# Low parts of all weight tiles on VectorE, and the whole attention-query projection ahead of the column sums

**Profiler page.** How to read it: one execution, slowest core, us unless ns; L and a number is a source line. 1 busy time by engine, 2 the same in 40 slices (tenths; PEclk the granted TensorE clock), 3 DMA queues, 4 the chain that set the end, 5 groups by cost and what they waited for, 6 DMA issues and landing times.

```text
span 986.1 us, 10807 instructions; the slowest of 8 cores (976.5 to 986.1 us)
## 1 busy us (share of the span) xinstructions
PE 931.1 (94%) x4137; PEld 757.9 (77%) x4137; DVE 696.0 (71%) x722; ACT 455.3 (46%) x519; POOL 451.2 (46%) x265
## 2 busy tenths in 40 slices
PE   5799999999999999998999999998999999688997
PEld 3587788888888888876788888877787878566776
DVE  4996765766667666568866767488645546979996
ACT  6552333332333333336455655346524325667564
POOL 3122533434335335447678778844102313427451
PEclk9899999999999999999999999999999999999999
DMA  7025324223323424459664373234413428789993
GB/s 238 22 65 160 104 78 139 97 86 115 121 86 96 139 70 140 147 138 255 221 214 133 124 220 111 64 128 146 157 55 117 139 86 275 236 263 315 318 312 115
DMA packets 66611, 148.96 MB, mean 151 GB/s; under 512 B 5248, under 2 KB 29184, under 8 KB 60672
## 3 DMA queue, kind: packets, MB, share of 16 engines
q1 hardware_dynamic: 54240, 135.86, 44.0%
q10 hardware_dynamic: 12320, 12.42, 4.2%
HBM read 127.54 MB, written 20.71 MB: 150 GB/s over the span
## 4 chain that ended last, share of the span: by engine, by line
PE 73%; DVE 8%; ACT 4%; DMA 3%; issue 3%; POOL 2%; ACTq 0%; DVEq 0%; SPq 0%
PE ps L779 52%; PE ps L939 18%; DVE wt_lo L1778 2%; ACT wt_hi L1288 1%; POOL lo L2460 1%; PE ps L1007 1%; DMA wt_raw<-w 1%; DMA st_b<-win 1%; DMA a_lo<-b_spill 1%; DVE t_lo L1891 1%; PE ps L957 1%; DVE rstd L1965 1%; DVE x L1934 1%; PE ps L1015 1%; DVE a_lo L1796 0%
## 5 line engine op out<-in xcount | busy, mean ns | idle before, releaser
L2389 POOL TENSOR_TENSOR wt_lo<-wt_raw,wt_hi 128x2048 fp32r<-128x2048 f32 (+1 forms) x18 | 91.7, 5094 | 174.4 <-ACT wt_hi L1288 174.3
L1934 DVE SCALAR_TENSOR_TENSOR x<-ps,x 128x512 f32<-128x512 f32 x140 | 94.3, 687 | 51.3 <-PE ps L779 50.0
L2399 POOL TENSOR_TENSOR gb<-gb,rstd 128x512 f32<-128x512 f32 x21 | 45.7, 2177 | 164.7 <-DVE gb L1854 143.6
L1778 DVE TENSOR_TENSOR wt_lo<-wt_raw,wt_hi 128x2048 fp32r<-128x2048 f32 (+1 forms) x30 | 98.7, 3302 | 7.4 <-ACT wt_hi L1288 7.4
L1288 ACT ACTIVATE wt_hi<-wt_raw 128x2048 fp32r<-128x2048 f32 (+1 forms) x48 | 89.8, 1894 | 22.7 <-DMA wt_raw<-w 22.7
L939 PE MATMUL ps<-wt_hi,a_hi 128*128 128x512 f32 (+1 forms) x200 | 78.1, 391 | 4.8 <-DVE wt_lo L1778 3.2
L939 PE MATMUL ps<-wt_hi,a_lo 128*128 128x512 f32 (+1 forms) x200 | 75.9, 379 | 0.0
L939 PE MATMUL ps<-wt_lo,a_hi 128*128 128x512 f32 (+1 forms) x200 | 75.9, 379 | 0.0
L779 PE MATMUL ps<-t_hi,hi 128*128 128x512 f32 x176 | 69.3, 394 | 6.5 <-DVE x L1934 6.2
L779 PE MATMUL ps<-t_hi,hi_b 128*128 128x512 f32 x168 | 66.1, 393 | 3.3 <-DVE gb L1854 3.3
L779 PE MATMUL ps<-t_lo,hi 128*128 128x512 f32 x176 | 68.5, 389 | 0.0
(11 more groups left out here) (386 smaller groups left out, 2466.2 us busy)
## 6 DMA issues: line engine op xcount, KB each, us to landing
wt_raw<-w SPq DMA_DIRECT2D x46, 1024.0 KB, 8.7
st_a<-win SPq DMA_DIRECT2D x21, 512.0 KB, 4.1
st_b<-win SPq DMA_DIRECT2D x21, 512.0 KB, 4.9
b_spill<-diff SPq DMA_DIRECT2D x41, 256.0 KB, 4.6
t_lo<-b_spill SPq DMA_DIRECT2D x20, 512.0 KB, 10.3
b_spill<-rawv SPq DMA_DIRECT2D x33, 256.0 KB, 5.0
x<-xT SPq DMA_DIRECT2D x16, 512.0 KB, 9.4
low_plain<-w SPq DMA_DIRECT2D x8, 1024.0 KB, 8.2
```

Source lines behind the costliest of these rows:

```text
L1778: dve.tensor_tensor(whole(wt_lo, t), whole(wt_raw, t), f32(whole(wt_hi, t)), ALU.subtract).then_inc(tile_lo_dve, 1)
L1934: dve.scalar_tensor_tensor(out=x[:, m, part], in0=ps[:, bank, :], scalar=0.5, in1=x[:, m, part], op0=ALU.mult, op1=ALU.add).then_inc(xacc, 1)
L2389: pool.tensor_tensor(whole(wt_lo, t), whole(wt_raw, t), f32(whole(wt_hi, t)), ALU.subtract).then_inc(tile_lo_pool, 1)
L2399: pool.tensor_tensor(gb[:, R], gb[:, R], rstd[:, R], ALU.mult).then_inc(g2_scaled, 1)
```

**Timings so far.**

| what | value |
|---|---|
| time, median of 2 runs | 1003.26 us (988.58 to 1017.94) |
| profiled execution, its own time | 987.86 us |
| its span on the slowest core (core 6) | 986.1 us |
| busy TensorE (PE) / VectorE (DVE) / ScalarE (ACT) / GpSimd (POOL) | 931.1 / 696.0 / 455.3 / 451.2 us |
| PE in 700 to 740 us | busy 40.00 of 40 us |
| PE in 835 to 862 us | busy 19.56 of 27 us |
| longest single wait of PE after 450 us | 5.5 us, for `high_cols` of line 2280 (low part of the merged branches) |

**Computes.**

```python
x = x + 0.5 * swiglu(rmsnorm(x, norm_ffn1), ffn1_w_in, ffn1_w_out)
h = rmsnorm(x, norm_mix)
q_r, k_r, v_r, g_r, q_a, k_a, v_a, gate_r, gate_a = split(h @ w_in)
y_ret = retention_branch(q_r, k_r, v_r, g_r, ...)      # two directions, group norm, swish gate, w_ret_out
y_att = window_attention_branch(q_a, k_a, v_a, sink, w_att_out)
x = x + (sigmoid(gate_r) * y_ret + sigmoid(gate_a) * y_att) @ w_out
x = x + 0.5 * swiglu(rmsnorm(x, norm_ffn2), ffn2_w_in, ffn2_w_out)
return rmsnorm(x, norm_final)
```

**Change tried.** GpSimd makes no low part any more; its 18 tiles go to VectorE, in the order of the tiles, at the places that the diff shows. One semaphore counts them. GpSimd keeps one multiplication of 128 x 512. TensorE computes both halves of the attention query and then the column sums.

```diff
-GROUPS = ["kv_a", "x_own", "sums", "q_a", "k0", ...
+GROUPS = ["kv_a", "x_own", "q_a", "sums", "k0", ...
-POOL_TILES = [0, 1, 3] + [t for t in range(7, TILE_AT["gate3.1"]) if t % 2 == 1] + [TILE_AT["gate3.1"]]
-POOL_TILES += [TILE_AT["mix.1"], TILE_AT["f_gate0.0"]] + [t for t in range(TILE_AT["f_gate1.0"], len(TILES) - 2) if t % 3 == 1]
-DVE_TILES = [t for t in range(len(TILES)) if t not in POOL_TILES]
...
             def wait_tile(t):
...
+                pe.wait_ge(tile_lo, t + 1)
...
-            project(1, "q_a", js=range(1))
+            begin("q_a")
+            project(1, "q_a").then_inc(group_done, 1)
             begin("sums")
             pe.wait_ge(acc_done, ADDS)
             column_sums(0, 0, of_rstd).then_inc(group_done, 1)
-            begin("q_a")
-            project(1, "q_a", js=range(1, 2)).then_inc(group_done, 1)
...
             def tile_low(t):
                 dve.wait_ge(tile_hi, t + 1)
-                dve.tensor_tensor(whole(wt_lo, t), whole(wt_raw, t), f32(whole(wt_hi, t)), ALU.subtract).then_inc(tile_lo_dve, 1)
+                dve.tensor_tensor(whole(wt_lo, t), whole(wt_raw, t), f32(whole(wt_hi, t)), ALU.subtract).then_inc(tile_lo, 1)
...
+                        if s == NS - 1 and n == 4:
+                            tile_low(0)
...
+            tile_low(1)
             tile_low(2)
+            tile_low(3)
             recip(BY_TOKEN)
...
             maxima(0)
-            tile_low(8)
+            tile_low(7)
             rotate_keys(2, "state1")
             normalise(0)
+            tile_low(8)
             weigh_values(2)
+            tile_low(9)
             rotate_keys(3, "state2")
...
             tile_low(18)
+            tile_low(19)
...
+            tile_low(TILE_AT["gate3.1"])
             dve.wait_ge(y_squared, 1)
...
             tile_low(23)
             low_merged(0)
             merge(1)
+            tile_low(24)
             tile_low(25)
             low_merged(1)
             tile_low(26)
+            tile_low(27)
             dve.wait_ge(gain2_loaded, 16)
             add_mixed(0)
...
                 for t in range(first, end):
-                    if t in DVE_TILES:
-                        tile_low(t)
+                    tile_low(t)
...
-            for t in POOL_TILES:
-                tile_low(t)
-                if TILES[t] == "gate3.0":
-                    pool.wait_ge(g_silu, 1)
-                    pool.wait_ge(gn_loaded, 16)
-                    pool.tensor_tensor(g_tok[:, :], g_tok[:, :], gn_gain[:, :], ALU.mult).then_inc(g_gained, 1)
+            pool.wait_ge(g_silu, 1)
+            pool.wait_ge(gn_loaded, 16)
+            pool.tensor_tensor(g_tok[:, :], g_tok[:, :], gn_gain[:, :], ALU.mult).then_inc(g_gained, 1)
```

More of the change, by code:

```diff
@@ L84 @@
 TILE_AT = {name: t for t, name in enumerate(TILES)}
-GROUPS = ["kv_a", "x_own", "sums", "q_a", "k0", "v0", "k1", "turn_ka", "turn_qa", "turn_k", "v1", "scores0",
+GROUPS = ["kv_a", "x_own", "q_a", "sums", "k0", "v0", "k1", "turn_ka", "turn_qa", "turn_k", "v1", "scores0",
           "k2", "state1", "v2", "turn_p0", "gate0", "k3", "state2", "v3", "scores1", "gate1",
@@ L372, in block_program @@
         tile_loaded = [sem(f"tile_loaded{s}") for s in range(len(wt_hi))]
-        tile_hi, tile_lo_dve, tile_lo_pool = sem("tile_hi"), sem("tile_lo_dve"), sem("tile_lo_pool")
+        tile_hi, tile_lo = sem("tile_hi"), sem("tile_lo")
         dist_loaded, grid_loaded, rope_loaded = sem("dist_loaded"), sem("grid_loaded"), sem("rope_loaded")
@@ L2205, in _ @@
             maxima(1)
+            tile_low(11)
             rotate_keys(4, "state3")
@@ L2209, in _ @@
             weigh_values(4)
+            tile_low(13)
             rotate_keys(5, "state4")
@@ L2225, in _ @@
             weigh_values(6)
+            tile_low(15)
             dve.wait_ge(decay_exp, 4)
@@ L2232, in _ @@
             rotate_keys(7, "state6")
+            tile_low(17)
             weigh_values(7)
             tile_low(18)
+            tile_low(19)
             dve.wait_ge(y_scaled, 1)
@@ L2385, in _ @@
         def _(pool):
-            def tile_low(t):
-                pool.wait_ge(tile_hi, t + 1)
-                pool.tensor_tensor(whole(wt_lo, t), whole(wt_raw, t), f32(whole(wt_hi, t)), ALU.subtract).then_inc(tile_lo_pool, 1)
             def scale_first(J):
```

**Outcome.** New time over old: 0.991, so faster.

| | before | changed |
|---|---|---|
| time, median of all executions | 987.88 us | 979.91 us |
| ratio to the kernel before, 95% interval | | 0.991 (0.9888 to 0.9933) |
| span of the slowest core in the profiled execution | 986.1 us (core 6) | 975.7 us (core 1) |
| end of VectorE's last multiplication (final norm), mean of the 8 cores | 978.0 us | 967.2 us |
| VectorE busy | 696.0 us, 722 instructions | 676.7 us, 744 instructions |

Some executions of every kernel, of the one before too, had a lower granted clock on some cores: the medians above hold them, the ratio, the times of the experiments and the means over the cores leave out such executions or (two in each of three traces) such cores, and the last two runs of the experiments had 0.86 to 0.91 on every core, so that their times stand only beside one another.

A forecast was written before the change was run, and what follows sets the result against it. TensorE was taken as full from 700 to 835 us, elsewhere waiting for late low parts, and capped by loads after 878 us. 5 + 1 + 3 + 2 - 1 = 10 us from 987.86 us gave 978 us, between 968 and 988 us.

The forecast's parts named there:

- up to 700 us: Before 700 us: 4.2 us from the unstretched second addition of squares, perhaps 1 us around 658 us; about 5 us gained.
- 700 to 835 us: From 700 to 835 us TensorE is already full, so a gain of 1 us at most.
- group norm and merged branches, around 854 us: Near 854 us: the merged branches' low part, unstretched, is 4 us earlier; the added tile 24 takes 1 us back.
- the two norms behind them: The two norms near 854 us give 1 to 2 us more; counted as 2 in the sum.
- last stage: After 878 us busy DMA queues and the loads of the last 17 tiles cap TensorE's earlier start; 1 us lost.
- the second query half moves ahead of the sums without delaying them: Before 700 us: with tiles 1 and 2 ready sooner, the query's second half precedes the column sums at no delay.
- A stretched step around 658 us costs TensorE perhaps 1 us more that returns: Around 658 us: a stretched step costs TensorE perhaps 1 us, regained by the change; part of the 5 us.
- VectorE's total hardly grows: Whole change: 18 tiles of 2.28 us add 41 us to VectorE; stretching of about that size goes away.
- last 17 tiles: After 878 us: the tiles whose loads cap what TensorE's earlier start is worth; 1 us lost.
- The way to the other side that was feared: Last stage: VectorE takes every tile in one order, late loads block hidden activations, five groups lose 3 to 4 us each; about 995 us.

The follow-up runs named there:

- the last two runs of the experiments: The changed kernel again, and it with the column sums between the query halves: 1055.14 us and 1052.43 us, beside 1063.50 us for the kernel before.

**Why the prediction was right, and which of its steps were not.**

The prediction was 978 us, a gain of 10 us; the measured 979.91 us is inside its range, the medians are 8.0 us apart, and the ends in the traces, as means over the cores, 10.9 us. The main cause is the one that it named: while GpSimd subtracts, VectorE's instructions with both inputs in SBUF stand still. The second addition of squares went from 5.40 to 1.23 us, and VectorE's busy time fell by 19.3 us although it took on 22 tiles, some 50 us of work at 2.28 us each. With GpSimd given the same kind of work for nobody, the changed kernel took 1009.93 us. With the tiles moved and the query left in its place, the kernel took 972.31 us: counted from VectorE's last read of the first feed-forward part, the moved tiles alone save 13.2 us by the traces, and the query's move gives 3.1 us of it back (by one pair of traces; the traces of a second pair did not show it).

The Trainium skill, "SBUF — State Buffer", "Who interferes with whom", says that a VectorE instruction with two SBUF inputs contends with a GpSimd instruction that reads SBUF; the same page, "Summary: rules for kernel authors", says that the second one to issue blocks fully until the first is done. The trace agrees: the 6.63 us tile of the kernel before ended at 686.09 us, 2.15 us after the end of the two GpSimd tiles that started at 672.75 us and took 11.19 us together.

Term by term, as differences of the means over the cores (0.7 of the first 3.0 us were there at VectorE's last read of the first feed-forward part):

| step of the sum | forecast gain, us | measured, us |
|---|---|---|
| up to 700 us | 5 | 3.0 |
| 700 to 835 us | 1 at most | 0.1 |
| group norm and merged branches, around 854 us | 3 | 5.3 |
| the two norms behind them | 2 | 0.5 |
| last stage | -1 | 1.8 |

- That "the second query half moves ahead of the sums without delaying them" was wrong. Its 12 products stand in front of the column sums of the squares, and behind the sums ScalarE makes the root, the copy of x and the high parts of tiles 4 and 5. On core 0 the root came 17.65 us after VectorE's last read of the first feed-forward part with the move and 14.92 us without. The forecast followed the tiles' loads and missed that ScalarE's order then decides. Counted from that read, the second keys are 2.3 us earlier than before with the move and 5.3 us without, where the forecast had 4.2 us (and 1 us ahead of the read).
- "A stretched step around 658 us costs TensorE perhaps 1 us more that returns" was not shown: TensorE's wait there was 1.6 us on the core profiled before and 2.9 us on the one profiled after, because VectorE now stands before tile 0, 2.10 us idle until its high part is there, with the next read of the results behind it. That read came 0.7 us earlier on the mean, but the cores' starts differ by more than that.
- "VectorE's total hardly grows" was too careful: the work added was some 50 us (22 tiles, not 18 and 41 us), and the total still fell by 19.3 us, so the stretching that went away was near 70 us, an estimate from these two.
- The gain around 854 us, where the merged branches' low part waits for stretched steps, was undersized: 5.3 us against 3. The group norm ahead of it had stretched steps too (3.06 us for a 0.69 us product), and 1.6 us came from there. The two norms behind it were oversized: 0.5 us against 2.
- The last stage was mis-sized both ways. No gain was counted inside it, yet TensorE reached the transposes of the second hidden group 15.0 us earlier than before (912.9 and 897.8 us on the mean), 6 us more than at 870 us. Then 4 us of this lead were lost, not 1: it was 10.9 us at the end. That the loads hold this stage is shown by the run with half of each late load left out, whose end came 7.9 us earlier than that of the changed kernel. The forecast's "last 17 tiles" were more: on the core profiled before, 24 loads of tiles were issued from 884 us on.
- The way to the other side that was feared, VectorE with every tile in one order blocking the hidden groups, did not come about: VectorE was busy 39.63 of the 50 us from 900 us on, against 47.88 us before.

The total came out right partly by luck, because these errors cancel.

**What to carry to other kernels.**

Before work is shared between VectorE and GpSimd, look in the timeline for instructions of one kind with two lengths: if the long ones end one usual length after a GpSimd instruction ends, the second engine is no second engine, and its work may be cheaper on the first. When a step is moved ahead of another, follow what hangs on the delayed one on every engine. Here the last stage, with a DMA share of 0.95 before and 1.00 after the change, gave a part of the lead back at its end (15.0 us became 10.9); price such a stage with a run that loads less.

**What the runs showed of the hardware.**

An instruction of VectorE that reads PSUM was not held. In the kernel before, GpSimd subtracted a tile from 711.09 us for 4.60 us, and the two products that VectorE made from PSUM under it kept the length that they have in the changed kernel, where GpSimd rests. The timelines of GpSimd and VectorE before, then of VectorE in the changed kernel:

```profile
711.09 4.60 POOL L2389 TENSOR_TENSOR wt_lo<-wt_raw,wt_hi 128x2048 fp32r<-128x2048 f32 x1 [27.15 <-ACT wt_hi L1288]
714.10 1.29 DVE L2120 TENSOR_TENSOR v_far<-ps,v_w 128x512 f32<-128x512 f32 x2 [4.66 <-PE ps L939]
```

```profile
710.64 1.29 DVE L2115 TENSOR_TENSOR v_far<-ps,v_w 128x512 f32<-128x512 f32 x2 [4.68 <-PE ps L933]
```

On the eight cores of the kernel before, all 59 tile subtractions of 128x2048 under the name `wt_lo` that VectorE began while GpSimd computed were stretched, and none of the 157 VectorE instructions that read PSUM and began there was. One SBUF input can be enough, as it seems: the 128x4 step that makes the group means (`y_mean`) took 1.07 us before, from 838.71 to 839.78 us, where GpSimd's multiplication of 128x512 ended at 839.75 us; in the changed kernel, where GpSimd rests then, it took 0.17 us.

That 16 tiles' worth of idle work on GpSimd can cost 30 us, more than twice the 13.2 us that its 22 useful tiles had cost net, had not been expected either. VectorE had all 60 tiles to make in that run, and it was busy 49.84 of the 50 us from 900 us on, against 39.63 us without the idle work; that the cost grows with what VectorE has left to do between the stops fits this, but no run tested it by itself.
